# Weaving the sample attention into the attention gate's projection, and the prompt attention into the conv gate's

## What was changed

The stages get the order queries, keys and values, conv gate, attention gate. The prompt attention is woven into the conv gate's tiles (its last three part units into the attention gate's). The sample attention is cut into 40 chunk steps and some before and behind, each in four parts; the attention gate's 256 slices of three products are written out, and a part of a step stands behind a slice. The product of the conv projection is stored to DRAM and read back tile by tile to be gated. The buffers shrink to fit beside the panels: two row buffers each for keys and values, one `kT`, one `PTs` of four slots, three banks for all turned tiles. Panels of the attention projection are loaded and split ahead.

```diff
-T_CONV, T_WC, T_MC, T_Q, T_KV, T_MA = 0, 48, 64, 80, 96, 120
+T_CONV, T_WC, T_Q, T_KV, T_MC, T_MA = 0, 48, 64, 80, 104, 120
+UNIT_AT = {4: NU, 12: NU + 1, 20: NU + 2}
-        krow = [at(f"krow{i}", [P, 4, KVW], o) for i, o in enumerate((A_KV, A_RING, A_RING + 8192, A_X + 8192, A_KV + 18432, A_X + 28672))]
-        kT = at("kT", [P, 2, NKV, 512], A_S + 24576)
-        PTs = at("PTs", [P, 20, P], A_RING + 35392)
+        kT = at("kT", [P, NKV, 512], A_GA)
+        krow = [at(f"krow{i}", [P, 4, KVW], A_MX + 8192 * i) for i in range(2)]
+        vrow = [at(f"vrow{i}", [P, 4, KVW], A_KV + 8192 * i) for i in range(2)]
+        PTs = at("PTs", [P, 4, P], A_KV + 27264)
+        STEPS = range(-3, N_KEY + 7)
+        def step_x(n):
+            return 26 + 4 * (n + 3) if n < 0 else 38 + n * 46 // 10
+        STEP_AT = {step_x(n) + part: (n, part) for n in STEPS for part in range(4)}
...
+            for n in range(2, N_KEY):
+                while 16 * (late - 5) + 20 < step_x(n - 2) + 3:
+                    late_panel(late)
+                    late += 2
+                keys_load(n)
...
-            dense_pe(T_MA, 16, act_hi, act_lo, (s_ev_a, EA_MA), (s_ev_a, EA_MA), between=lambda i, j: unit_pe(8 * i + 2 * j),
+            dense_pe(T_MC, 16, act_hi, act_lo, (s_ev_a, EA_MC), (s_ev_a, EA_MC), between=lambda i, j: unit_pe(8 * i + 2 * j),
                      after=lambda i, j: unit_pe(8 * i + 2 * j + 1), written_out=True, banks=2)
+            def take_bank(key):
+                n = FILLED[key]
+                if n >= 3:
+                    pe.wait_ge(s_bank[FILL_ENG[n - 3]], FILL_NO[n - 3])
+                return bank[2 + n % 3]
...
+            def sample_pe(n, part):
+                m, c = divmod(n, NCH)
+                if part == 0:
+                    if 0 <= n - 6 < N_KEY:
+                        weigh_chunk(n - 6)
+                    if 1 <= n <= N_KEY:
+                        scores(n - 1)
+                    if c == 2 and m + 1 < NB:
+                        compressed_scores(m + 1)
+                    if 0 <= n < N_KEY:
+                        key_turn(n, 0)
+                        key_turn(n, 1)
+                elif part < 3:
+                    if 0 <= n < N_KEY:
+                        key_turn(n, 1 + part)
...
+                else:
+                    if 0 <= n - NCH < N_KEY:
+                        prob_turn(n - NCH)
...
+            for x in range(16 * 16):
+                t, ch, k = x // 16, x // CH % 2, x % CH
...
+                mm(out, w_hi[:, buf, k, :], act_hi[:, kk, :], start=(kk == 0), stop=False)
+                mm(out, w_lo[:, buf, k, :], act_hi[:, kk, :], start=False, stop=False)
+                last = mm(out, w_hi[:, buf, k, :], act_lo[:, kk, :], start=False, stop=(kk == KT - 1))
+                if k == CH - 1:
+                    last.then_inc(s_chunk, 1)
+                if x in UNIT_AT:
+                    unit_pe(UNIT_AT[x])
+                if x in STEP_AT:
+                    sample_pe(*STEP_AT[x])
...
+            for x in range(16 * 16):
+                t, r = divmod(x, 16)
+                if r == 1 and t:
+                    hi(0, 4, T_MA + t + 1, 1)
+                    ev_gate_a(t - 1)
+                if r == 9:
+                    hi(0, 4, T_MA + t + 2, 0)
+                if x in UNIT_AT:
+                    unit_act(UNIT_AT[x])
+                if x in STEP_AT:
+                    sample_act(*STEP_AT[x])
+            hi(0, 4, T_MA + 17, 1)
+            ev_gate_a(15)
```

More of the change, by code:

```diff
@@ new lines, in build_step @@
+        PTcs = [at(f"PTcs{i}", [NC_S, P], A_GA + 16384 + 512 * i) for i in range(2)]
+        ga_st = at("ga_st", [P, 2, NT], A_GA + 17408)
+        os_row = at("os_row", [P, P], A_GA + 19968)
+        krow = [at(f"krow{i}", [P, 4, KVW], A_MX + 8192 * i) for i in range(2)]
+        vnew = at("vnew", [NSTEP, 2, KVW], A_MX + 16384)
+        vrow = [at(f"vrow{i}", [P, 4, KVW], A_KV + 8192 * i) for i in range(2)]
+        S_s = at("S_s", [P, NSTEP + PAST + NSTEP], A_KV + 16384)
+        W_s = at("W_s", [P, NSTEP + WIN + NSTEP], A_KV + 24640)
@@ L273, in build_step @@
+        C_s = at("C_s", [P, P], A_KV + 26752)
+        PTs = at("PTs", [P, 4, P], A_KV + 27264)
+        PTn = at("PTn", [NSTEP, 2, P], A_KV + 29312)
+        st3 = [at(f"st{i}", [P, 20], A_KV + 30336 + 96 * i) for i in range(3)]
+        og = at("og", [P, 4], A_KV + 30624)
         mask_w = at("mask_w", [P, WIN + NSTEP], A_RBC)
@@ L276, in build_step @@
         grp = at("grp", [P, P], A_ROW + 160)
-        z_s = at("z_s", [P, NSB], A_M + 7904)
         sc1 = at("sc1", [P, NSB], A_ROW + 672)
[L279 to L284, removed]
+        z_s = at("z_s", [P, NSB], A_T2)
+        sc2 = at("sc2", [P, NSB], A_T2 + 160)
+        selb = at("selb", [P, NSB], A_T2 + 320)
+        top8 = at("top8", [P, 8], A_T2 + 480)
+        q_s = [at(f"q_s{i}", [P, P], A_T2 + 512 + 512 * i) for i in range(2)]
         rowi = at("rowi", [P, 4], A_ROW + 832, I32)
@@ L289, in build_step @@
         grpf = at("grpf", [P, P], A_X + 26688)
[L290 removed]
+        assert A_KV + 30640 <= A_GA and A_MX + 20480 <= A_RING
         y_rows = at("y_rows", [P, 3, D], A_HI)
@@ L387, in build_step @@
         s_mxm = sem("conv_branch_gated")
-        s_mxsp = sem("conv_branch_spilled")
-        s_gast = [sem(f"attn_gate_tile_stored{i}") for i in range(4)]
+        s_mxsp = sem("conv_product_spilled")
+        s_wcl = [sem(f"conv_product_tile_back{i}") for i in range(3)]
+        s_mcst = [sem(f"conv_branch_tile_stored{i}") for i in range(3)]
+        s_gast = [sem(f"attn_gate_tile_stored{i}") for i in range(2)]
         s_gal = [sem("attn_gate_back"), sem("attn_gate_rest_back")]
@@ L407, in build_step @@
         s_oev = sem("unit_out_stored")
[L408 to L411, removed]
+        s_mask = sem("sample_masks_made")
         s_kall = sem("all_new_rows_copied")
[L413 to L416, removed]
+        s_kd = [sem(f"sample_keys_loaded{i}") for i in range(2)]
+        s_vd = [sem(f"sample_values_loaded{i}") for i in range(2)]
+        s_vn = sem("sample_new_values_loaded")
+        s_cd = sem("sample_compressed_keys_loaded")
+        s_cv = sem("sample_compressed_values_loaded")
+        s_fill = sem("sample_turned_bank_filled")
+        s_bank = [sem("sample_turned_bank_copied_act"), sem("sample_turned_bank_copied_dve")]
+        s_cmp = sem("sample_compressed_scores_done")
+        s_nev = sem("sample_new_scores_masked")
+        s_new = sem("sample_queries_copied")
+        s_cexp = sem("sample_compressed_exp_step")
         s_hidh = sem("hidden_hi_ready")
@@ new lines, in step_x, with count_fill @@
+        def step_x(n):
+            return 26 + 4 * (n + 3) if n < 0 else 38 + n * 46 // 10
+        STEP_AT = {step_x(n) + part: (n, part) for n in STEPS for part in range(4)}
+        FILLED, FILL_ENG, FILL_NO = {}, [], []
+        def count_fill(key, eng):
+            FILLED[key] = len(FILL_ENG)
+            FILL_ENG.append(eng)
+            FILL_NO.append(FILL_ENG.count(eng))
+        for n in STEPS:
+            if 0 <= n < N_KEY:
+                for h in range(NKV):
+                    count_fill(("key", n, h), h % 2)
+            if 0 <= n - NCH < N_KEY:
+                count_fill(("prob", n - NCH), (n - NCH) % NCH % 2)
+                if n % NCH == NCH - 1:
+                    count_fill(("new", n - NCH), 1)
@@ new lines, in chunk_dmas, with score_cols, new_score_cols, window_cols @@
+        def chunk_dmas(n):
+            return sum(16 if k % NCH == NCH - 1 else 64 for k in range(n % 2, n + 1, 2))
+        def score_cols(m, f):
+            at0 = NSTEP + 512 * f
+            if m % 2:
+                return slice(at0 - (NSTEP if f == 0 else 0), at0 + 512)
+            return slice(at0, at0 + 512 + (NSTEP if f == 3 else 0))
+        def new_score_cols(m):
+            return slice(0, NSTEP) if m % 2 else slice(NSTEP + PAST, PAST + 2 * NSTEP)
+        def window_cols(m):
+            return slice(0, NSTEP + WIN) if m % 2 else slice(NSTEP, WIN + 2 * NSTEP)
@@ L596, in keys_and_window @@
[L596 to L616, removed]
+            for k in range(8):
+                if k == 4:
+                    sp.wait_ge(s_ev_d, ED_WA + CREDIT)
+                    sp.dma_start(wc_d, mx[:, :, :]).then_inc(s_mxsp, 16)
+                panel(T_Q + 2 * k, w_in[:, :, COL_Q + 256 * k:COL_Q + 256 * k + 256])
@@ new lines, in _, with keys_load @@
+            dense(T_KV, 24, lambda c: w_in[:, :, ds(c + COL_KV, 256)])
+            dense(T_MC, 16, lambda c: w_in[:, :, ds(c + COL_MC, 256)])
+            def keys_load(n):
+                m, c = divmod(n, NCH)
+                if n >= 2:
+                    sp.wait_ge(s_fill, FILLED["key", n - 2, NKV - 1] + 1)
+                if c == NCH - 1:
+                    sp.dma_start(krow[n % 2][:, :, :], win[m:m + 1, :, :, 0, :].rearrange("a p c n -> p (a c) n")).then_inc(s_kd[n % 2], 16)
+                else:
+                    for pg in range(4):
```

(301 more changed lines are left out.)

672 lines of the change are left out of this document (223 added, 449 removed).

## The computation

```python
h = rmsnorm(x, g1) * (1 + sc1) + sh1
parts = split(h @ w_in)      # q | 3 x (k, v) | g_nsa | u, b_gate, c_gate | m_attn | m_conv
q, k_cmp, v_cmp, k_slc, v_slc, k_win, v_win, g_nsa, u_in, b_gate, c_gate, m_attn, m_conv = parts
o_cmp, o_slc, o_win, ... = nsa_fn(q, kv, cw)     # compressed, selected and window branch
g = sigmoid(g_nsa)
o_attn = g[0] * o_cmp + g[1] * o_slc + g[2] * o_win
z = b_gate * short_conv(c_gate * u_in)
mixed = sigmoid(m_attn) * (o_attn @ w_attn_proj) + sigmoid(m_conv) * (z @ w_conv_proj)
x = x + g1 * (mixed @ w_out)
x = x + g2 * (square(relu(h2 @ w_mlp1)) @ w_mlp2)
```

## Where the time went without the edit

| | before |
|---|---|
| median of 3 runs | 3147.96 us (3147.46 to 3148.9) |
| profiled execution | 3154.32 us, span 3152.6 us |
| TensorE matmul busy | 3065.6 us (97%), 22454 instructions |
| VectorE, ScalarE, GpSimd busy | 1531.2 (49%), 1192.0 (38%), 440.4 us (14%) |
| DMA | 624.26 MB, mean 198 GB/s |
| chain that ended last | PE 93%, DMA 2%, DVE 1%, SyncE's queue 1%, issue 1%, ACT 1% |

### One profiled run, no edit

One profiled execution on the slowest core, in us unless ns is written; L12 is line 12 of the kernel. 1 busy time (PEld: TensorE's weight loads), 2 busy tenths in 40 slices (PEclk: granted clock), 3 DMA queues, 4 the chain that ended last, 5 costly groups with the idle time before them and its releaser, 6 DMA issues.

```text
span 3152.6 us, 59099 instructions
## 1 busy us (share of the span) xinstructions
PE 3065.6 (97%) x22454; PEld 2813.5 (89%) x22454; DVE 1531.2 (49%) x2660; ACT 1192.0 (38%) x1824; POOL 440.4 (14%) x584
## 2 busy tenths in 40 slices
PE   7999999999999999999999899999799999999998
PEld 6787877899999999999998555999799999999998
DVE  5333335454554433333675666655544444444454
ACT  5333334232332332333665333433432332433433
POOL 5444442000100100000101333000000000000000
PEclk9999999999999999999999999999899999999999
DMA  8766665677887876755432999654344545454442
GB/s 259 265 193 199 209 197 177 215 227 254 276 275 259 278 259 196 231 161 162 131 109 94 365 367 322 227 173 154 103 144 156 142 151 159 135 158 146 147 150 98
DMA packets 430271, 624.26 MB, mean 198 GB/s; under 512 B 14791, under 2 KB 358792, under 8 KB 428960
## 3 DMA queue, kind: packets, MB, share of 16 engines
q1 hardware_dynamic: 373058, 411.16, 40.9%
q0 software_dynamic: 56208, 210.81, 20.0%
q10 hardware_dynamic: 864, 0.34, 0.0%
HBM read 603.52 MB, written 35.25 MB: 203 GB/s over the span
## 4 chain that ended last, share of the span: by engine, by line
PE 93%; DMA 2%; DVE 1%; SPq 1%; issue 1%; ACT 1%; POOL 0%; POOLq 0%; DVEq 0%; ACTq 0%
PE bank L1465 22%; PE bank L1467 22%; PE bank L1466 22%; PE bank L1392 4%; PE bank L1390 4%; PE bank L1391 4%; PE bank L1333 3%; PE bank L1650 3%; PE bank L1421 2%; PE bank L1676 2%; PE bank L1354 1%; PE bank L1610 1%; DMA sb_raw<-in_w_in 1%; PE bank L1582 1%; DMA sb_x_rows<-in_x_sample 1%
## 5 line engine op out<-in xcount | busy, mean ns | idle before, releaser
L2001 DVE TENSOR_TENSOR sb_w_lo<-sb_raw,sb_w_hi 128x1024 fp32r<-128x1024 f32 x592 | 723.9, 1225 | 672.8 <-ACT sb_w_hi L986 645.6
L1465 PE MATMUL bank<-sb_act_hi,sb_w_hi 128*128 128x320 f32 x3200 | 1003.3, 314 | 21.9 <-DVE sb_act_lo L2028 13.6
L1466 PE MATMUL bank<-sb_act_hi,sb_w_lo 128*128 128x320 f32 x3200 | 992.7, 310 | 0.0
L1467 PE MATMUL bank<-sb_act_lo,sb_w_hi 128*128 128x320 f32 x3200 | 992.6, 310 | 0.0
L986 ACT ACTIVATE sb_w_hi<-sb_raw 128x1024 fp32r<-128x1024 f32 x592 | 623.7, 1055 | 855.8 <-PE bank L1467 825.9
L1465 PEld LDWEIGHTS bank<-sb_act_hi,sb_w_hi 128*128 128x128 f32 x3200 | 605.0, 189 | 34.5 <-issue 25.0
L1466 PEld LDWEIGHTS bank<-sb_act_hi,sb_w_lo 128*128 128x128 f32 x3200 | 605.1, 189 | 0.0
L1467 PEld LDWEIGHTS bank<-sb_act_lo,sb_w_hi 128*128 128x128 f32 x3200 | 604.3, 189 | 0.0
L1945 DVE TENSOR_TENSOR sb_keyT_lo<-bank,sb_keyT_hi 128x512 fp32r<-128x512 f32 x256 | 176.9, 692 | 295.9 <-ACT sb_keyT_hi L923 295.5
L1465 PE MATMUL bank<-sb_hid_hi,sb_w_hi 128*128 128x320 f32 x1024 | 317.5, 310 | 0.0
L1467 PE MATMUL bank<-sb_hid_lo,sb_w_hi 128*128 128x320 f32 x1024 | 316.4, 309 | 0.0
(11 more groups left out here) (385 smaller groups left out, 3341.6 us busy)
## 6 DMA issues: line engine op xcount, KB each, us to landing
sb_raw<-in_w_mlp SPq DMA_DIRECT2D x64, 2048.0 KB, 9.1
sb_raw<-in_w_in SPq DMA_DIRECT2D x60, 2048.0 KB, 8.4
sb_ada_half<-in_w_ada POOLq DMA_DIRECT2D x64, 1024.0 KB, 8.1
sb_ada_raw<-in_w_ada SPq DMA_DIRECT2D x16, 2048.0 KB, 16.6
sb_krow<-in_cache_nsa_kv SPq DMA_DIRECT2D x128, 256.0 KB, 7.0
sb_vrow<-in_cache_nsa_kv POOLq DMA_DIRECT2D x128, 256.0 KB, 6.1
sb_raw<-in_w_conv_proj SPq DMA_DIRECT2D x8, 2048.0 KB, 8.6
sb_raw<-in_w_attn_proj SPq DMA_DIRECT2D x8, 2048.0 KB, 8.9
```

What stands on the lines that cost most here:

```text
L1465: mm(out, w_hi[:, buf, k, :], x_hi[:, kk, :], start=(kk == 0), stop=False)
L1466: mm(out, w_lo[:, buf, k, :], x_hi[:, kk, :], start=False, stop=False)
L1467: last = mm(out, w_hi[:, buf, k, :], x_lo[:, kk, :], start=False, stop=(kk == KT - 1))
L2001: V.tensor_tensor(w_lo[:, buf], raw[:, (t // 2) % 2, CH * ch:CH * ch + CH, P * (t % 2):P * (t % 2) + P], w_hi[:, buf].bitcast(F32), ALU.su ...
```

## Expected

The matrix engine, busy 97% of the span, was taken as the bound, so only its holes could be won. 40 - 3 (leftover prompt units) - 6 - 10 - 4 = 17 us gave 3131 us, range 3102 to 3153 us.

## Measured

Change in run time: +0.99%.

The changed kernel took 3181.61 us (median of 4 runs, 3173.47 to 3183.04) beside 3148.43 us (4 runs, 3147.46 to 3149.9): the ratio is 1.0099, with a 95% interval of 1.0087 to 1.0111, so it is slower by some 31 us. The profiled execution is the quickest of the four, 3173.47 us with a span of 3171.7 us; it shows 19 us of the loss against the profiled execution of before.

A forecast was written before the change was run, and what follows sets the result against it.

The forecast's parts named there:

- another 4 us: Woven sample attention: loads of 101 MB in about 338 us, two chunks ahead, panels in the same queue, lose 4 us.
- the slow clock: Sample attention run alone: clock at 0.74 in 1740 to 1760, counted within the 40 us that could be won.
- The ceiling of 40 us: Sample attention, some 268 us alone: at most 40 us beyond pure matrix work (start, end, small waits) can go.
- 228 us of pure matrix work: Sample attention: eight sequences of matrix work, 8 x 29.83 x 0.958, about 228 us of some 268 us.
- The 96% of busy time: Steady part of the sample attention before: matrix engine 96% busy, one sequence in 29.83 us; small waits are 4%.
- the 18.59 us: Start of the sample attention before: 18.59 us behind the first key loads, part of the 40 us.
- 10 us for single buffers and late copies: Woven sample attention: one buffer each for turned keys and probabilities, prompt copies needed; 0.25 us on 40 steps, 10 us lost.
- the rival that put 48 us on them: Weave: single buffers and in-order copies, mixed with panel rounding, cost over 1.2 us a step; 3165 us; slower had 0.12.
- 6 us at the end: End of the sample attention: output projection still waits for the last head to be turned, rounded and split; 6 us lost.

## Review

### Why the prediction was wrong

The forecast was 3131 us, 17 us faster; measured were 3181.61 us, 31 us slower. The direction was wrong, and one term made it so.

- **Main cause.** In the stage where the sample attention is woven into the attention gate, the keys' loads stand behind 2 MB weight panels in one in-order queue, only two chunks ahead, and TensorE waits: 48.4 us for key rows, up to 12.9 us at a time, against 5.9 us before. With the panels sent in quarters between the key chunks, same queue and same bytes, the kernel took 3140.32 us (ratio to before 0.9976); with the panels on another engine's queue 3149.95 us; with seven panels cut to a sixteenth 3128.12 us. With keys and values cut to an eighth as well it took 3108.88 us (0.9868), 73 us less than the changed kernel (1.0099). About 39 of the 73 us are the burst ahead of the keys, which the quarters took away. The other 34 us went only when the bytes of panels, keys and values went; whether more row buffers would have hidden them wasn't tried.
- **The failed step: "another 4 us" for loads.** The step spread 101 MB evenly over 338 us and found 300 GB/s below the 371 GB/s seen before, so it put 4 us on the loads; they cost some 73. Two things were wrong in it. The load isn't even, by an estimate from the trace: in the 40 chunk steps at 6.8 us each (their pace between the waits), 2 MB of keys and values ask for 308 GB/s (a chunk counted as 1.05 MB), and a 2 MB panel every 32 slices, seven steps or 48 us, asks for 44 more; 352 GB/s leaves almost nothing to catch up with. And a mean says nothing of order: a panel sent at 1771.81 us, which ScalarE first rounded at 1840.77, some 69 us later, stood ahead of keys needed within 10. The prediction had named both facts, two chunks ahead and panels in the same queue, and priced them from the mean.
- **Clock.** The prediction counted the slow clock as won for good. It came back: after a 12.9 us wait the granted clock was 0.51 for some 5 us and the dense products took 0.27 us instead of 0.15, and 20 us stretches with long waits show 0.66 and 0.76. With the loads of panels, keys and values all thin the clock is 1.00 from 1600 to 1800.
- **The ceiling of 40 us, and 228 us of pure matrix work.** Too cautious: five woven steps take 6.8 x 5 = 34 us, of which 23 dense triples of 0.44 us are 10, so a sequence costs TensorE 24 us, not 28.6. The 96% of busy time that the trace of before shows for the steady part held time in which the engine wasn't at its peak. The rows show where: before, four turns of keys (L1650) and eight products with the values (L1676) took turns, 20 such pairs in a sequence, while the weave runs 32 products with the values in one go (L1733) and the turns in groups of eight and four (L1683). From the two chains, before and after:

```profile
1818.16 0.59 PE bank L1650 x4
...
1818.75 0.36 PE bank L1676 x8
...
1807.62 1.01 PE bank L1733 x32
...
1809.49 1.03 PE bank L1683 x8
...
1810.95 0.44 PE bank L1683 x4
```

  For a chunk that is 3.8 us before and 2.9 us after, over 4 us in a sequence; no run changed this order alone. The faster pace also raised the demand on the DMA. And the 18.59 us that the prediction put at the start are the time of the key loads in the chain; TensorE stood only 5.9 us for key rows in that stage.
- **10 us for single buffers and late copies.** Near in size: 12.2 us of waits for `PTs` on ScalarE and 1.8 on VectorE. So the rival that put 48 us on them and ended at 3165 us had the direction for a reason that the runs don't bear out. The cause of most of these waits was another than the forecast's: the sigmoid of the gate and the exponentials take turns on ScalarE, 13 and 11 table loads of 1.28 us; with the sigmoid made a copy these waits fell to 3.6 us. The Trainium skill, ScalarE activation tables: per-element evaluation and per-set limits, section What a function is on this engine, gives 1283 ns for one such load, and this trace agrees (1283 ns).
- **6 us at the end.** Right: 5.7 us of waiting for `act_lo`.
- **Not foreseen.** In the MLP four waits of about 1.6 us (6.6 us in all, half of them put down to "issue") stand in the changed kernel, the like (up to 2.2 us) in all its variants, and none in the one before. Nothing there was edited; the cause wasn't tried and stays open.

The Trainium skill, DMA: Bandwidth & Descriptors, section Queues, rings and completion order, says that descriptors of one queue are consumed in ring order while each DMA engine goes round between queues; the runs agree, since moving the panels to a second queue cut the longest key wait from 12.9 to 4.8 us. The Trainium skill, DMA: Bandwidth & Descriptors, section Issuing engines are not separate DMA queues, says that issuing from several engines saves only the issue time; in this kernel it was worth some 34 us (ratios 1.0099 and 0.9991), because a transfer needed early no longer stood behind one needed late.

### What to carry to other kernels

When two streams of loads come to share a queue, check for each transfer what stands ahead of it and when it is needed, at the pace of the stage's inner step; a mean rate under the limit proves nothing. A large transfer with slack goes out in pieces behind the urgent ones, or on another queue. Expect a faster engine to raise the demand, and price a stall with the slow clock that follows it.

### What the runs showed of the hardware

- A load of 256 KB queued on SyncE behind a 2 MB panel held up its issue for 5.52 us (0.34 us in the median of such loads), so that the queue's program stood still too. With the panels on the other queue or in quarters no such issue took over 1 us, though a quarter's own took up to 4.85 us.
- Sending the same bytes in 512 KB pieces between urgent loads was worth about as much as a second queue: 0.9976 and 0.9991 of the time before, the intervals overlapping.
- After 12.9 us of idleness the granted clock was 0.51 for some 5 us; the dense products took 0.27 us in that time, in place of 0.15.
- The same turns and products took TensorE 2.9 us a chunk in longer groups of one kind, and 3.8 us where groups of four and eight alternated; no run tried the order alone.
